# Work-area rows lent as extra gather slots at three places of a two-layer diffusion step

## The chip, the cores and the metric

One core of one Trainium2 chip runs the whole program. The metric is the device time of one execution in microseconds; lower is better. Engines: PE multiplies matrices, DVE (VectorE) and ACT (ScalarE) work on vectors, POOL (GpSimd) here only issues indirect loads, SP issues plain loads and stores.

## What is computed

Two layers over one context tile (128 tokens) and one latent sequence (256 tokens, two tiles), D = 1024. Each layer does, for the context and then for the latent tokens: modulation and norm, one input projection into three mixers (pooling, a two-way scan, differential attention), an output projection, and an expert retrieval. The retrieval is what the change touches:

```python
def peer_ffn(h, lp):
    q = (xt @ lp["peer_wq"]).reshape(n_tok, PEER_HEADS, 2, PEER_HALF)
    s = jnp.einsum("thmd,mhnd->thmn", q, lp["peer_keys"])
    v1, i1 = lax.top_k(s[:, :, 0], 16)
    v2, i2 = lax.top_k(s[:, :, 1], 16)
    ...
    top_s, pos = lax.top_k(cand_s, 16)
    idx = jnp.take_along_axis(cand_i, pos, axis=-1)
    g = jax.nn.softmax(top_s, axis=-1)
    ...
        act = jnp.einsum("td,thkd->thk", xb, u_tab[ib])
        return jnp.einsum("thk,thkd->td", jax.nn.gelu(act) * gb, v_tab[ib])
```

Every token picks 16 experts in each of 8 heads, so a tile of 128 tokens needs 128 picks of a row of 1024 numbers from table `peer_u` for each token, and 128 from `peer_v`.

## The kernel before, in words

**Steps.** The program is four steps k = 0 to 3: context and latent of layer 0, context and latent of layer 1. A context step has one tile, a latent step two. A step projects (weights come in chunks of 2 MB over SP's queue), mixes, projects out, and chooses its experts: PE computes queries ("pq") and score products ("ps", line 1002), DVE does the top-k.

**Gathers.** One "row" of the gather is one indirect load of 128 x 1024 numbers (512 KB): pick r of every token of a tile. There are 1536 of them in one list, `stream`, each named (kind, step, tile, pick). POOL issues them in that order at line 676. DVE takes the dot product of a U row with the tokens (line 1843); PE adds the weighted V rows (line 1057). Gathered rows of a step run beside the dense work of the next one, by a table of plans that sets, for every pause of the dense work, which rows DVE and PE take there (`gather_plans`, line 2003). `after_step[k]` is the number of the first row that is used once step k's dense work is over: 28, 288, 728 and 1056.

**Slots.** A row lands in a slot. Ten slots are the `ring`. More are lent for a range of row numbers, first <= n < last, as long as the place is free of its own tenant: seven in the work area beside the context step (rows 288 to 727, four of them to 767), eight in its left part (728 to 767), eight in the weight chunks' places `wring` (from 1024 on), sixteen over the whole work area (from 1056 on), and a few in `hn`, `mod_g` and `mod_norms`. Row n takes, of the slots free to it, the one least recently used (`slot_of`, `held_before`). The list `extra` holds the lent ranges.

**Waits.** Before row n POOL waits for the row that was in the slot to be used (the counters `u_used` and `v_used`), for the choice that names the rows, and at the first row of a lent range for the former tenant (`left_by`). PE, DVE and ACT use `st.L`, the work area `work`, for the dense work of a step; ACT writes the convolution's input `xraw` in `dense()`, lines 1159 to 1187.

Of the kernel before, what the change touches and what calls it, by code (L numbers as in the profile page):

```python
# [25 lines left out]
D = 1024  # L26
DB = D // P
# [13 lines left out]
CHUNK = 512  # L41
BANKS = 4
RING = 10
# [6 lines left out]
SHARE = 16  # L50
QUAD = 32
LENT_FROM, LENT_UNTIL = 16, 96
TURNED_FROM, TURNED_UNTIL = 28, 40
LAG = 19
GAP = 3
# [10 lines left out]
W_SLOTS = 2  # L66
# [74 lines left out]
class Marks:  # L141
# [11 lines left out]
    def after(self, name, *key):  # L153
        if not self.known:
            return self.sems[name], 1
        return self.sems[name], self.known[name, *key]
# [9 lines left out]
def build_pass(nc, io, where, known):  # L166
    jobs, events = known or ({}, {})
    stack = ExitStack()
    with stack:
# [9 lines left out]
        u_used = stack.enter_context(nc.semaphore("u_used"))  # L179
        v_used = stack.enter_context(nc.semaphore("v_used"))  # L180
# [17 lines left out]
        mod_norms = sb("mod_norms", 2 * CHUNK)  # L198
        mod_norm = [mod_norms[:, n * CHUNK:(n + 1) * CHUNK] for n in range(2)]
        n_const = sum(n for _, n in where.values())  # L200
        const = sb("const", n_const)
        par = sb("par", 520)
# [18 lines left out]
        def region(at, n):  # L221
            return work[:, at:at + n]
# [133 lines left out]
        def number(key):  # L356
            return jobs.get(key, 0)

        def bank(*key):
            return psum[number(key) % BANKS]  # L360
# [5 lines left out]
        def full(*key):  # L366
            return sems["psum_full", number(key) % BANKS], number(key) // BANKS + 1
# [27 lines left out]
        for st in steps:  # L395
            k, last = st.k, st.T - 1
# [12 lines left out]
            if k == 0:  # L409
                late = [(("mod", *which), ("mod", *which)) for which in MOD_LATE]  # L410
                chunks += late[:1] + [((name, 1), (name, 1, steps[1].T - 1)) for name in "qk"] + late[1:]
        chunk_no = {key: n for n, (key, _) in enumerate(chunks)}

        w_places = [held[:, :] for held in wring] + [region(10288, DB * CHUNK)]
# [15 lines left out]
        def chunk_used(n):  # L430
            key = chunks[n][1]
            return after("mod_used", *key[1:]) if key[0] == "mod" else full(*key)
# [17 lines left out]
        stream, after_step = [], {}  # L450
# [7 lines left out]
        row_no = {key: n for n, key in enumerate(stream)}  # L458
        slots = [held[:, :] for held in rows]
        extra = []  # L460

        def spare(views, first, last):
            extra.append((range(len(slots), len(slots) + len(views)), first, last))
            slots.extend(views)
# [6 lines left out]
        spare([wring[i][:, j * D:(j + 1) * D] for i in range(W_SLOTS) for j in range(DB * CHUNK // D)],  # L471
              row_no["u", STEPS - 1, 0, 0], len(stream))
        spare([region(i * D, D) for i in range(16)], after_step[STEPS - 1], len(stream))
        lent = len(slots)
        lent_from, turned_from, lent_until, turned_until = {}, {}, {}, {}
        for k in (1, 3):
# [26 lines left out]
        def used_by(kind, n):  # L503

            return sum(key[0] == kind for key in stream[:n])
# [139 lines left out]
        @block.gpsimd  # L645
        def _(pool):
            for n, (kind, k, t, r) in enumerate(stream):
                col = (steps[k].X + t) * PICKS
                if kind == "u" and r == 0:

                    pool.wait_ge(*after("indexed", k, t, 0))
                if kind == "u" and k == 0 and r == PARTS[1][0] * TOPK:

                    pool.wait_ge(*after("indexed", k, t, 1))
                if kind == "v" and r == 0:

                    pool.wait_ge(*after("picked", k, t))
                if held_before[n] is None and slot_of[n] in (0, 4):
                    pool.wait_ge(*chunk_used(w_last[3 + slot_of[n] // 4]))
                if n in left_by:  # L660
                    pool.wait_ge(*after(*left_by[n]))
                if n == lent_from[1]:
                    pool.wait_ge(*after("h_kept", 0, 0))
                if n == turned_from[1]:
                    pool.wait_ge(*full("hT1", 1, 1, 1))
                if n == lent_from[3]:
                    pool.wait_ge(*after("mod_whole", "next"))
                    pool.wait_ge(*after("x_new", 1, 1))
                    pool.wait_ge(*after("h_kept", 2, 0))
                if n == turned_from[3]:  # L670
                    pool.wait_ge(*full("hT1", 3, 1, 1))
                if held_before[n] is not None:
                    before = stream[held_before[n]]
                    pool.wait_ge(u_used if before[0] == "u" else v_used, used_after[before])
                table, at = (io["peer_u"], idx) if kind == "u" else (io["peer_v"], vidx)
                nc.gpsimd.indirect_dma_start(  # L676
                    slots[slot_of[n]], None, table,
                    bass.IndirectOffsetOnAxis(ap=at[:, col + r:col + r + 1], axis=0))\
                    .then_inc(row_landed[slot_of[n]], 16)
# [3 lines left out]
        def _(pe):  # L683
# [350 lines left out]
            def gather(kind, k, t, i):  # L1034
                if kind == "v" and t == 0 and i == (PICKS - SHARE) // UNIT:

                    pe.wait_ge(*taken("modr", "last"))
                    widen(steps[k], 5, "mod_g2")
                if kind != "v":
                    return  # L1040
                if i == 0 and ("v", k, t, 0) != first_v:

                    pe.wait_ge(*after("acc_free", *previous_tile(steps, k, t)))
                r = i * UNIT
                if r % SHARE == 0:

                    pe.wait_ge(*after("vw", k, t, r // SHARE))
                w = vw_of(k, t, r // SHARE)
                for pair in (0, 2):
                    two = [row("v", k, t, r + j) for j in (pair, pair + 1)]  # L1050
                    for _, landed, count in two:
                        pe.wait_ge(landed, count)
                    for half in range(2):
                        for j in (pair, pair + 1):
                            at = (r + j) % SHARE * QUAD
                            lane = QUAD * ((j + 2 * half) % 4)
                            ins = mm(acc[half][lane:lane + QUAD, :], w[:, at:at + QUAD],  # L1057
                                     two[j - pair][0][:, half * CHUNK:(half + 1) * CHUNK], start=(r == 0), stop=(r + 4 == PICKS))
                            if half:
                                ins.then_inc(v_used, 1)  # L1060
# [5 lines left out]
        def _(act):  # L1066
# [30 lines left out]
            def carry(dst, src, *key, scale=1.0):  # L1097
                act.wait_ge(*full(*key))
                A(dst, src, ACT.Copy, scale=scale).then_inc(*take(*key))  # L1099

            def middle_tap(st, b):
                act.wait_ge(*full("xb", st.k, b))
                A(st.L.conv[:, b, 0:st.N], bank("xb", st.k, b)[:, 0:st.N], ACT.Identity, scale=conv_w[:, b, 2:3],
                  bias=conv_b[:, b:b + 1])
# [57 lines left out]
            def dense(st):  # L1162
                k, T, N = st.k, st.T, st.N
# [4 lines left out]
                for t in range(T):  # L1168
                    carry(dtraw[:, 8 * t:8 * t + 8], bank("dt", k, t)[:, 0:8], "dt", k, t)
                act.wait_ge(*after("par_in", st.layer))  # L1170
                for b in (4, 5):
                    middle_tap(st, b)
                    carry(st.L.xraw[:, b, 2:2 + N], bank("xb", k, b)[:, 0:N], "xb", k, b)
# [166 lines left out]
            act.wait_ge(*after("cond_in"))  # L1340
            A(cond[:, :], cond[:, :], ACT.Silu).then_inc(*mark("cond_ready"))
            run_beside(steps, plans, modulation_first, opening, tile_ahead, dense, gather)


# [814 lines left out]
```

## Time and profile before

| what | value |
|---|---|
| median of 3 runs | 2750.08 us (2749.76 to 2753.48) |
| the profiled execution | 2758.0 us |
| its span | 2756.1 us |
| mean granted TensorE clock | 0.712 |
| PE, DVE, POOL busy | 55%, 56%, 53% of the span |
| moved by DMA | 969.43 MB, mean 352 GB/s |

The span is the time from the first to the last recorded instruction of the profiled execution, and all times of the trace are in microseconds from its start. The views used below are: the page (busy time of an engine, the load of a queue, the chain of work that ended last), the windows (busy time of each engine and load of the DMA engines in a stretch), the waits of an engine by releaser, the timeline (one line for an instruction or a run of the same, with the idle time ahead of it and what ended it), and the chain in order of time. In a timeline, `[24.16 <-DVE dots L1843]` says that the engine was idle for 24.16 us and that DVE's instruction at line 1843 released it.

### The profile page before, as it was taken

To read this page: it belongs to the slowest core of one execution; us is meant where nothing else is said; L and a number is where in the kernel's file an instruction comes from. 1 tells how busy PE (TensorE), PEld (TensorE's weight loads), DVE (VectorE), ACT (ScalarE), POOL (GpSimd) and SP (SyncE) were. 2 spreads that over 40 slices of the span, in tenths; PEclk is the share of its full clock that TensorE was granted. 3 is DMA by queue.
4 is the path that set the end of the run, shared out by engine and by line. 5 is a ranking of instruction groups with operands and counts; after the bars stand their busy time and mean duration, and the time that the engine had idled before them with its cause. 6 is when DMAs were issued, how large, how long until landed. Compare 5 with 4: busy or idle time off the path is not lost.

```text
span 2756.1 us, 20652 instructions
## 1 busy us (share of the span) xinstructions
PE 1521.5 (55%) x6676; PEld 675.7 (25%) x6676; DVE 1539.9 (56%) x4131; ACT 271.5 (10%) x667; POOL 1455.6 (53%) x1540
## 2 busy tenths in 40 slices
PE   6897758786224554556447676868400344452466
PEld 2463423460012210113312342354000010010012
DVE  0359863756876546564370866574795844445501
ACT  1321222010000110100000132111000000000000
POOL 0005444526466566666556635544746666666664
PEclk9998876886566665567778787978655565556568
DMA  9979987979699999999979988977969999999997
GB/s 369 411 311 376 407 324 261 343 306 349 248 388 414 411 407 355 368 412 410 401 273 360 372 339 319 354 298 279 366 254 379 351 360 382 375 359 373 387 351 266
DMA packets 238045, 969.43 MB, mean 352 GB/s; under 512 B 26314, under 2 KB 28746, under 8 KB 227954
## 3 DMA queue, kind: packets, MB, share of 16 engines
q0 software_dynamic: 221184, 805.40, 76.3%
q1 hardware_dynamic: 16754, 162.71, 14.6%
q8 instruction: 54, 0.88, 0.1%
q14 instruction: 53, 0.43, 0.0%
HBM read 964.87 MB, written 3.15 MB: 351 GB/s over the span
## 4 chain that ended last, share of the span: by engine, by line
DVE 26%; PE 26%; issue 18%; POOL 11%; another core or an unknown queue 9%; DMA 7%; ACT 3%; SPq 0%; DVEq 0%; ACTq 0%
PE acc L1057 10%; PE psum L1011 6%; DVE ring L1843 6%; POOL work L676 5%; POOL ring L676 4%; DVE work L1843 2%; DVE work L1432 2%; DMA ring<-peer_v_in,vidx 2%; PE psum L767 2%; POOL wring L676 2%; DVE work L1429 1%; PE psum L777 1%; DMA ring<-peer_u_in,idx 1%; PE psum L987 1%
## 5 line engine op out<-in xcount | busy, mean ns | idle before, releaser
L676 POOL DMA_INDIRECT ring<-peer_u_in,idx x435 | 410.6, 944 | 522.4 <-DVE idx L1535 207.3
L1843 DVE CUSTOM_DVE_ANT_0 ring<-ring,h_kept 128x1024 f32<-128x1024 f32 x435 | 512.1, 1218 | 176.1 <-DMA ring<-peer_u_in,idx 126.6
L676 POOL DMA_INDIRECT ring<-peer_v_in,vidx x423 | 405.6, 959 | 370.2 <-PE acc L1057 134.6
L1057 PE MATMUL acc<-ring,vw 128*32 128x512 f32 x1528 | 336.5, 829 | 244.6 <-DMA ring<-peer_v_in,vidx 127.9
L1057 PE MATMUL acc<-work,vw 128*32 128x512 f32 x696 | 157.9, 751 | 297.5 <-DVE vw L1824 171.3
L1843 DVE CUSTOM_DVE_ANT_0 work<-work,h_kept 128x1024 f32<-128x1024 f32 x198 | 236.2, 1219 | 136.5 <-DMA work<-peer_u_in,idx 86.0
L676 POOL DMA_INDIRECT work<-peer_v_in,vidx x232 | 217.8, 939 | 112.8 <-issue 64.0
L676 POOL DMA_INDIRECT work<-peer_u_in,idx x198 | 186.1, 940 | 92.1 <-issue 52.9
L1011 PE MATMUL psum<-work,wring 128*128 128x256 f32 (+1 forms) x896 | 183.2, 365 | 63.9 <-issue 61.6
L767 PE MATMUL psum<-wring,work 128*128 128x512 f32 (+1 forms) x432 | 176.2, 564 | 43.7 <-DMA wring<-w_in_in 23.7
L1011 PEld LDWEIGHTS psum<-work,wring 128*128 128x128 f32 x896 | 157.9, 214 | 91.7 <-issue 73.7
L1057 PEld LDWEIGHTS acc<-ring,vw 128*32 128x32 f32 x1528 | 59.4, 130 | 470.5 <-issue 440.4
L1099 ACT ACTIVATE work<-psum 128x512 f32<-128x512 f32 (+3 forms) x224 | 92.8, 428 | 673.8 <-remote 270.1
L1057 PEld LDWEIGHTS acc<-work,vw 128*32 128x32 f32 x696 | 34.8, 125 | 398.3 <-issue 349.2
L767 PEld LDWEIGHTS psum<-wring,work 128*128 128x128 f32 x432 | 82.7, 208 | 138.2 <-issue 106.0
L1429 DVE MAX8 work<-work 128x8 f32<-128x128 f32 (+1 forms) x288 | 52.7, 253 | 99.4 <-ACT work L1099 85.4
L1057 PE MATMUL acc<-ring,work 128*32 128x512 f32 x164 | 67.7, 789 | 72.8 <-issue 56.0
L1843 DVE CUSTOM_DVE_ANT_0 wring<-wring,h_kept 128x1024 f32<-128x1024 f32 x68 | 81.1, 1219 | 43.9 <-DMA wring<-peer_u_in,idx 28.7
L676 POOL DMA_INDIRECT wring<-peer_u_in,idx x68 | 64.5, 948 | 47.9 <-DVE dots L1843 28.1
L987 PE MATMUL psum<-wring,work 128*128 128x512 f32 x192 | 87.7, 617 | 2.6 <-ACT work L1270 2.6
L755 PE MATMUL psum<-const,hn 128*128 128x128 f32 x96 | 18.2, 354 | 119.5 <-DVE hn L1417 85.5
L777 PE MATMUL psum<-work,wring 128*128 128x256 f32 (+1 forms) x288 | 63.9, 382 | 29.3 <-ACT work L1099 16.0
(243 smaller groups left out, 2062.3 us busy)
## 6 DMA issues: line engine op xcount, KB each, us to landing
wring<-w_in_in SPq DMA_DIRECT2D x17, 2048.0 KB
wring<-peer_wq_in SPq DMA_DIRECT2D x14, 2048.0 KB
wring<-mod_w_in SPq DMA_DIRECT2D x10, 2048.0 KB
ring<-mod_w_in SPq DMA_DIRECT2D x9, 2048.0 KB, 11.8
wring<-w_out_in SPq DMA_DIRECT2D x8, 2048.0 KB
work<-mod_w_in SPq DMA_DIRECT2D x5, 2048.0 KB, 14.1
ring<-peer_u_in,idx POOLq DMA_INDIRECT x435
ring<-peer_v_in,vidx POOLq DMA_INDIRECT x423
```

Source lines behind the costliest of these rows:

```text
L676: nc.gpsimd.indirect_dma_start(slots[slot_of[n]], None, table, bass.IndirectOffsetOnAxis(ap=at[:, col + r:col + r + 1], axis=0))\
L755: ins = tr(p[:, i * P:(i + 1) * P], hn[st.X + t][:, b * P:(b + 1) * P], ident)
L767: ins = mm(p[:, 0:n], st.L.hT[0][:, b, t * P:(t + 1) * P], w[:, b, slot:slot + n], start=(b == 0), stop=(b == DB - 1))
L777: ins = mm(p[:, 0:st.N], w[:, b, i * P:(i + 1) * P], st.L.hT[0][:, b, 0:st.N], start=(b == 0), stop=(b == DB - 1))
L987: ins = mm(p[:, :], st.L.catT[:, b, t * P:(t + 1) * P], chunk("wo", k, cc)[:, b, :], start=(b == 0), stop=(b == DB - 1))
L1011: ins = mm(p[:, 0:N], chunk("wq", k, b // 4)[:, kb, (b % 4) * P:(b % 4 + 1) * P], st.L.hT[1][:, kb, 0:N], start=(kb == 0), stop=(kb == DB ...
L1057: ins = mm(acc[half][lane:lane + QUAD, :], w[:, at:at + QUAD], two[j - pair][0][:, half * CHUNK:(half + 1) * CHUNK], start=(r == 0), stop= ...
L1099: A(dst, src, ACT.Copy, scale=scale).then_inc(*take(*key))
L1429: d(V.max(top[:, b * TOPK + 8 * r:b * TOPK + 8 * r + 8], values[:, b * width:(b + 1) * width]))
L1432: d(V.max_index(index[:, b * TOPK + 8 * r:b * TOPK + 8 * r + 8], top[:, b * TOPK + 8 * r:b * TOPK + 8 * r + 8], values[:, b * width:(b + 1 ...
L1843: V.tensor_tensor_reduce(held, held, h_kept[:, :], 1.0, 0.0, ALU.mult, ALU.add, dots[:, dots_at(k, t) + r:dots_at(k, t) + r + 1]).then_inc ...
```

## The change

Three windows of extra slots are added to `extra`. The slots are the existing places in the work area, so no memory is added.

- From row `row_no["v", k - 1, 0, 80]`, the V row 80 of the context tile that step k works beside, to `after_step[k]`: for k = 1 (rows 208 to 287) eight slots, two of the seven beside the context step and six of the eight on the left; for k = 3 (rows 976 to 1055) four of the sixteen.
- For rows 768 to 783, the first sixteen U rows of step 2: five of the slots on the left.

POOL waits at rows 208 and 976 until the last score product of the step's second tile is done. ACT, in steps 2 and 3, waits before it writes `xraw` until all rows before 288, or before 784, have been used.

```diff
+SCORED_FROM, BEGUN_UNTIL = 80, 16
...
+        in_beside, in_left, in_all = RING, RING + 7, RING + 7 + 8 + W_SLOTS * DB * CHUNK // D
+        scored = {k: row_no["v", k - 1, 0, SCORED_FROM] for k in (1, 3)}
+        begun = row_no["u", 2, 0, BEGUN_UNTIL]
+        extra.append((range(in_beside, in_beside + 2), scored[1], after_step[1]))
+        extra.append((range(in_left + 2, in_left + 8), scored[1], after_step[1]))
+        extra.append((range(in_left + 2, in_left + 7), row_no["u", 2, 0, 0], begun))
+        extra.append((range(in_all + 4, in_all + 8), scored[3], after_step[3]))
+        lent_by_step = {2: after_step[1], 3: begun}
...
+                if n == scored[1]:
+                    pool.wait_ge(*full("ps", 1, 1, 3))
+                if n == scored[3]:
+                    pool.wait_ge(*full("ps", 3, 1, 3))
...
                 act.wait_ge(*after("par_in", st.layer))
+                if k in lent_by_step:
+
+                    act.wait_ge(u_used, used_by("u", lent_by_step[k]))
+                    act.wait_ge(v_used, used_by("v", lent_by_step[k]))
```

The order in which rows are loaded and used stays as it is; what moves is where they land. Two places show it, both on POOL, where one line is a run of rows into one buffer; `ring` is the ten slots, `work` the work area, `wring` the weight chunks' places, `hn`, `mod_g` and `mod_norms` others that are lent. The line of the load is 676 before and 689 in the change.

Step 1, from row 240 or so: the last V rows of the context tile and the first U rows of the latent step. Before:

```order
L676 DMA hn<-peer_v_in,vidx 128x1024
L676 DMA mod_g<-peer_v_in,vidx 128x1024
L676 DMA ring<-peer_v_in,vidx 128x1024 x32
L676 DMA ring<-peer_u_in,idx 128x1024 x32
L676 DMA work<-peer_u_in,idx 128x1024 x7
```

The same place now:

```order
L689 DMA ring<-peer_v_in,vidx 128x1024 x10
L689 DMA work<-peer_v_in,vidx 128x1024 x8
L689 DMA ring<-peer_v_in,vidx 128x1024 x2
L689 DMA ring<-peer_u_in,idx 128x1024 x8
L689 DMA work<-peer_u_in,idx 128x1024 x8
L689 DMA ring<-peer_u_in,idx 128x1024 x10
L689 DMA work<-peer_u_in,idx 128x1024 x11
```

The 32 U rows from row 256 on, which all went round in the ten ring slots, now go round in eighteen, eight of them in the work area.

Step 3, the last V rows of the second context tile and the first U rows of the last latent step. Before:

```order
L676 DMA ring<-peer_v_in,vidx 128x1024 x8
L676 DMA wring<-peer_u_in,idx 128x1024 x8
L676 DMA ring<-peer_u_in,idx 128x1024 x2
L676 DMA mod_norms<-peer_u_in,idx 128x1024
L676 DMA ring<-peer_u_in,idx 128x1024 x8
L676 DMA wring<-peer_u_in,idx 128x1024 x8
```

The same place now:

```order
L689 DMA work<-peer_v_in,vidx 128x1024
L689 DMA wring<-peer_u_in,idx 128x1024 x8
L689 DMA work<-peer_u_in,idx 128x1024 x3
L689 DMA ring<-peer_u_in,idx 128x1024 x4
L689 DMA mod_norms<-peer_u_in,idx 128x1024
L689 DMA ring<-peer_u_in,idx 128x1024 x6
L689 DMA work<-peer_u_in,idx 128x1024
L689 DMA wring<-peer_u_in,idx 128x1024 x8
```

Nineteen slots lay between a row of the weight chunks' places and the next row into the same place; now 23 do, four of them in the work area.

## Rows read from the trace of the kernel before

**Rows 1.** The page: DMA queue (packets, MB, share), and the chain by engine.

```profile
q0 software_dynamic: 221184, 805.40, 76.3%
...
DVE 26%; PE 26%; issue 18%; POOL 11%; another core or an unknown queue 9%; DMA 7%; ACT 3%; SPq 0%; DVEq 0%; ACTq 0%
```

**Rows 2.** Windows: us, PE, PEld, DVE, ACT, POOL busy (x), PEclk, DMA share, GB/s.

```profile
700.00:750.00 50.00, 9.40 (x44) 1.42 (x36) 39.88 (x146) 1.54 (x4) 17.98 (x20) 0.50 0.57 205
750.00:800.00 50.00, 8.99 (x20) 4.65 (x21) 40.17 (x76) 2.90 (x8) 35.12 (x38) 0.53 1.02 403
...
1500.00:1550.00 50.00, 35.52 (x103) 13.99 (x102) 31.32 (x59) 5.24 (x12) 30.61 (x33) 0.79 0.88 330
...
2050.00:2100.00 50.00, 0.00 (x0) 0.00 (x0) 37.53 (x64) 0.00 (x0) 37.64 (x41) 0.50 1.03 410
```

**Rows 3.** Waits of POOL: us in total, times, longest us.

```profile
POOL ring L676 <- DVE dots L1843: 228.4, 75, 24.2
```

**Rows 4.** Timeline of POOL, 744 to 851: start us, us, what [idle <-releaser].

```profile
744.32 0.94 POOL L676 DMA_INDIRECT ring<-peer_u_in,idx  x1 [24.16 <-DVE dots L1843]
...
808.04 0.94 POOL L676 DMA_INDIRECT ring<-peer_u_in,idx  x1 [0.31 <-issue]
...
850.68 0.94 POOL L676 DMA_INDIRECT work<-peer_u_in,idx  x1 [1.27 <-DVE dots L1843]
```

**Rows 5.** Timeline of DVE, 802 to 873.

```profile
802.81 1.22 DVE L1843 CUSTOM_DVE_ANT_0 ring<-ring,h_kept 128x1024 f32<-128x1024 f32 x1
...
849.19 1.22 DVE L1843 CUSTOM_DVE_ANT_0 work<-work,h_kept 128x1024 f32<-128x1024 f32 x1
...
872.38 1.22 DVE L1843 CUSTOM_DVE_ANT_0 ring<-ring,h_kept 128x1024 f32<-128x1024 f32 x1 [4.23 <-DMA ring<-peer_u_in,idx]
```

**Rows 6.** The chain in order of time, 742 to 929: start us, us, what.

```profile
742.82 1.22 DVE ring L1843
...
854.44 1.13 DVE work L1843
855.85 0.94 POOL work L676
...
908.12 20.46 DMA ring<-peer_u_in,idx
```

**Rows 7.** Timeline of POOL, 1500 to 1575.

```profile
1522.04 0.94 POOL L676 DMA_INDIRECT ring<-peer_u_in,idx  x1 [6.14 <-DVE dots L1843]
...
1574.82 0.93 POOL L676 DMA_INDIRECT hn<-peer_u_in,idx  x1 [6.79 <-DVE dots L1843]
```

**Rows 8.** The chain, 1540 to 1604, and two rows of DVE's and PE's timelines.

```profile
1540.25 33.56 another core or an unknown queue
...
1573.32 1.22 DVE L1843 CUSTOM_DVE_ANT_0 hn<-hn,h_kept 128x1024 f32<-128x1024 f32 x1
...
1603.61 14.00 PE L767 MATMUL psum<-wring,work 128*128 128x512 f32 x32 [2.67 <-DMA wring<-w_in_in]
```

**Rows 9.** Timeline of POOL, 2031 to 2153.

```profile
2031.53 0.94 POOL L676 DMA_INDIRECT wring<-peer_u_in,idx  x1 [27.13 <-DVE dots L1843]
...
2152.20 0.94 POOL L676 DMA_INDIRECT work<-peer_u_in,idx  x1 [6.22 <-DVE dots L1843]
```

**Rows 10.** Timeline of DVE, 2071 to 2088.

```profile
2071.13 1.22 DVE L1843 CUSTOM_DVE_ANT_0 work<-work,h_kept 128x1024 f32<-128x1024 f32 x1
...
2087.26 1.22 DVE L1843 CUSTOM_DVE_ANT_0 work<-work,h_kept 128x1024 f32<-128x1024 f32 x1 [1.31 <-issue]
```

**Rows 11.** Timelines of PE and POOL at row 976.

```profile
1886.47 4.73 PE L1002 MATMUL psum<-work 128*128 128x128 f32 x40 [0.47 <-ACT work L1099]
...
1906.23 0.93 POOL L676 DMA_INDIRECT ring<-peer_v_in,vidx  x1 [0.30 <-issue]
```

**Rows 12.** Timelines of DVE (row 783) and PE, step 3.

```profile
1537.67 1.22 DVE L1843 CUSTOM_DVE_ANT_0 ring<-ring,h_kept 128x1024 f32<-128x1024 f32 x1
...
1560.27 0.17 PE L767 MATMUL psum<-wring,work 128*128 128x8 f32 x1 [0.49 <-issue]
```

## The prediction, made before the change was run

> **What bounds the kernel now.** I read the page first [rows 1]. No engine is busy for 60% of the span, the gather queue (q0, the indirect loads of POOL) holds its share of the DMA engines for 76.3% of it, and the chain that ended last is spread over DVE and PE (26% each), issue, POOL and DMA. So there is no one bound: a saving counts only in a stretch where the chain goes over what is saved. The windows [rows 2] show which stretches those are. While POOL feeds the queue the DMA engines are full (750 to 800: 1.02, 403 GB/s; 2050 to 2100: 1.03, 410 GB/s); in 700 to 750 they are at 0.57. The waits of POOL [rows 3] say why: for 228.4 us in 75 waits it has no slot to write, because DVE has not yet taken the dot products of the U rows in them; the longest is 24.2 us. The change gives slots at three of those places, so each place is read by itself: POOL's timeline for the hole and for where POOL is stopped next, DVE's for what releases the slot, the chain for what the end depends on meanwhile.
>
> **Unit prices.** Undisturbed, POOL starts a row every 1.24 us: 0.94 busy, 0.30 idle (the start of the row at 744.32 ends 0.94 later, the next follows 0.30 us behind it [rows 4]). At the 403 GB/s of the full window a row of 524,288 bytes takes 1.30 us, so POOL's own pace nearly fills the engines and one slot is worth at most about 1.24 us of transfer moved ahead. DVE takes a row each 1.14 us (1.22 each, overlapped [rows 5]).
> The Trainium skill ("DMA: Bandwidth & Descriptors", section "Where 436 GB/s comes from") puts the limit of loads from HBM at about 358 GB/s for a core. By that, as an estimate, a row costs 1.46 us and the eight rows below 11.7 us in place of 9.9. The windows do not agree: they move 403 and 410 GB/s, so the rows' price is kept.
>
> **Part 1, eight more slots from row 208 to 288 (latent step 1).** The V rows 208 to 255 gain nothing, since POOL is not short of slots there for more than a few us and PE waits for landings, not issues; I cost them at 0. The U rows of the second tile's stream start at 256. Now POOL issues ten, then stands 24.16 us until DVE has read row 256 at 742.82 [rows 4, 6]. With eighteen slots it issues eight more in the hole: 8 x 1.24 = 9.9 us of transfers go into engines that are 43% empty. That fits: 9.9 is less than 24.16.
> What is that worth at the end? From 742.82 to 854.44 the chain is DVE row after row [rows 6]; it finds its rows landed, so nothing moves there. From row 288 both kernels have the same 17 slots, so POOL's lead is cut back where a slot comes free late. Counting through the slots, row 313 takes the place of row 296, which DVE reads at 802.81 and leaves at 804.03 [rows 5]; POOL issues it at 808.04 now [rows 4]. So of 9.9 us of lead at most 808.04 - 804.03 - 0.3 = 3.7 survive row 313. Row 341 (850.68) is issued 1.27 us after POOL was ready, when DVE's row that began at 849.19 ends at 850.41: the lead of POOL is 0 there. But the engines have been full since about 750, and 3.7 us more of their work is done by then. From 855.85 the chain is POOL's issues and then a landing of 20.46 us at 908.12 [rows 6], and DVE waits 4.23 us for a row at 872.38 [rows 5]: that stretch is bound by the queue's backlog, and a backlog shorter by 3.7 us shows in full. **-3.7 us.** Bounds: 0 (if the DVE rows between, in the same order, take the lead back), and -9.9 (if slots come free earlier as well).
>
> **Part 2, five more slots at rows 768 to 783 (change to the second context tile).** POOL stands 6.14 us before row 778 at 1522.04 [rows 7], in engines at 0.88 in that window [rows 2]. The five slots fill this. But at row 815 POOL waits 6.79 us again, until 1574.82, for the slot whose row DVE reads at 1573.32 behind the rotation of queries and keys: the lead ends in a longer wait there. Meanwhile the chain is PE's input projection and the weight chunks of SP's queue: 33.56 us from 1540.25 for a wait on weights, then PE's 14.00 us at 1603.61 [rows 8]. The gather queue is not empty before that under either kernel, so the chunk keeps its share. **0**; bounds 0 and -6.1.
>
> **Part 3, four more slots from row 976 to 1056 (latent step 3).** The hole is 27.13 us, to 2031.53 [rows 9], so 4 x 1.24 = 5.0 us go into it. Behind it, POOL is stopped again at 2152.20, after 6.22 us, for DVE [rows 9]; from there it issues to the end with no stop for a slot, and the end hangs on that. So the lead of 5.0 is turned into a wait of about 11 before 2152.20 unless DVE gets there sooner, which it does not: its rows there are slow of themselves (next part). **0**; bounds 0 and -5.0.
>
> **Added waits.** POOL waits at rows 208 and 976 for the last score product of the second tile. The tighter one is row 976: the PE group at 1886.47 ends at 1891.20, and POOL comes there at 1906.23 [rows 11], 15 us later. If PE came later than POOL, all rows behind would be late; it doesn't. ScalarE waits, before it writes the convolution's input in steps 2 and 3, until all rows that could lie there are read. In step 3 row 783 is read by DVE at 1537.67, and the product that ScalarE carries before the wait begins at 1560.27 [rows 12]; 22 us lie between, and in step 2 the distance is larger. **0**.
>
> **Sum.** -3.7 + 0 + 0 + 0 = -3.7. The profiled execution took 2758.0 us (its span 2756.1), which would be 2754.3. The median of the runs is 2750.08, 7.9 us under the profiled one, and gives **2746.4 us**. A change within 0.2%, 5.5 us, cannot be told from none here; -3.7 is within.
>
> **Rivals.**
> *A, the leads are kept.* POOL's later stops at 808, 850 and 2152 depend on when DVE is done, and DVE itself idles before single rows for a reason that the profile shows only as "issue": from 2076 on a row each 2.79 us, with 1.31 idle ahead of it (the row at 2087.26), where just before, at 2071.13, none is idle [rows 10]. If this idling is tied to the landings of that time, or is absent in an unprofiled run, DVE releases sooner. Then part 1 gives up to -9.9 and part 3 -5.0; with part 1 whole and part 3 none the time is 2740.2, with both 2735.2; with -3.7 and -5.0 it is 2741.4. For it: the DMA engines are nearly the bound from 2050 to the end, and 12 rows more fall into idle engines. Against: the releases at 850.41 and 2152 are rows of the trace.
> *B, slower.* The eight and four rows put the engines into full load earlier, and DVE's slowed spell could be the price of full load. One slowed row costs 2.79 - 1.14 = 1.65 us [rows 10]. The place is DVE's run of U rows after 2031.53, where four rows' worth of transfers start ahead; the point from which it decides is four more slowed rows than now: 6.6 us longer and above the 5.5 that tell, while part 1's 3.7 is also lost if the rows that DVE reads from 788 us on suffer the same. 2750.1 + 6.6 = 2756.7. For it: the spell falls in the window with 1.03 [rows 2]. Against: rows at 2060 to 2075 are not slow under the same load.
> The Trainium skill ("Runtime: NRT & Kernel Launch", section "Instruction fetch mechanics") says that an engine's instructions are fetched ahead of it and that this is mostly hidden; by that rule a full DMA is no cause for idling on the engine and B would have no mechanism, 0 in place of 6.6. The idle of 1.31 us stands in the trace, and nothing there names its cause.
> *C, nothing at all.* The added slots get used (the order shows it), but DVE takes all lead back before 855: 2750.1. For it: POOL's lead is 0 at 850.68 by the same count that gives 3.7 before it.
>
> **From these to the numbers.** The forecast (part 1 alone, -2 to -5.5) gets 0.38; A 0.42; C 0.10; B 0.10. A is as large because it holds three separate chances; each of its outcomes lies at a different time, so -3.7 remains the likeliest single one. Faster by over 0.2%: A, 0.42. Within: the forecast and C, 0.48. Slower: B, 0.10. The range reaches down to 2737, which leaves out A's last cases (0.08), and up to 2753, which leaves out most of B (0.09); the bounds -3.7 - 5.0 and 0 lie in it. The forecast's own range is 2744.6 to 2748.
>
> **What the changed profile would show.** The hole at 720 to 744 begins about 10 us later and is 14 us; the window 700 to 750 moves about 4 MB more. Row 313 is issued 3 to 4 us sooner, right at a release by DVE, row 341 at its old time, and DVE's wait at 872 falls from 4.23 to about 0.5. The hole before 1522 is gone and that before 1574 is about 12 us. The hole before 2031 is 22 us and that before 2152 about 11. The prediction is wrong if the stops at 850 and 2152 come earlier by more than the chain does, if POOL waits at rows 208 or 976 for PE, or if DVE's slow spell grows or shrinks by more than four rows.

## The result and the profile after

The change makes the kernel **slower: ratio 1.0063, 95% interval [1.0046, 1.0080]** (medians of 26 runs each, 2774.37 us against 2757.81 us for the kernel before in the same sessions; the ratio leaves out one execution of the change that took 3604.06 us). The profiled execution took 2776.1 us, span 2774.2, against 2758.0 and 2756.1.

The page of the changed kernel, in the order of [rows 1]; the line of the loads is 689 now and that of the dot products 1860:

```profile
q0 software_dynamic: 221184, 805.40, 75.8%
...
issue 30%; PE 25%; DVE 23%; POOL 8%; another core or an unknown queue 6%; DMA 6%; ACT 2%; SPq 0%; DVEq 0%; ACTq 0%; POOLq 0%
```

As many packets and bytes as before, but "issue" has 30% of the chain where it had 18%: more of it is time in which an engine waited for nothing that the profile shows. (The chain is one path, and others can be nearly as late; the places below are what counts.)

POOL's timeline after, against [rows 4, 9]:

```profile
760.38 0.94 POOL L689 DMA_INDIRECT ring<-peer_u_in,idx  x1 [34.34 <-DVE dots L1860]
...
859.85 0.94 POOL L689 DMA_INDIRECT work<-peer_u_in,idx  x1 [6.55 <-DVE dots L1860]
...
2057.44 0.93 POOL L689 DMA_INDIRECT wring<-peer_u_in,idx  x1 [33.67 <-DVE dots L1860]
...
2172.70 0.94 POOL L689 DMA_INDIRECT work<-peer_u_in,idx  x1 [6.44 <-DVE dots L1860]
```

The two holes should have shrunk from 24 and 27 us to 14 and 22. They grew to 34.34 and 33.67, though more rows are issued ahead of them. What ends them is DVE's first U row, and that comes 16 us later than before (742.82 in [rows 6]):

```profile
758.88 1.22 DVE L1860 CUSTOM_DVE_ANT_0 ring<-ring,h_kept 128x1024 f32<-128x1024 f32 x1
```

So the loss is in the top-k of the second tile, ahead of the place where the prediction began to look. The windows of 10 us there, of the kernel before:

```profile
680.00:690.00 10.00, 7.34 (x32) 1.35 (x28) 9.19 (x66) 0.00 (x0) 5.67 (x7) 0.66 0.96 349
690.00:700.00 10.00, 5.45 (x29) 0.83 (x32) 6.67 (x43) 1.09 (x2) 6.17 (x7) 0.74 0.98 367
...
710.00:720.00 10.00, 2.74 (x16) 0.73 (x12) 6.29 (x41) 0.00 (x0) 7.56 (x9) 0.50 0.95 337
```

and of the change:

```profile
680.00:690.00 10.00, 9.40 (x32) 1.99 (x28) 5.25 (x31) 1.63 (x4) 7.56 (x9) 0.50 1.02 413
690.00:700.00 10.00, 4.99 (x17) 0.84 (x9) 1.85 (x9) 0.00 (x0) 4.97 (x6) 0.67 1.03 409
...
710.00:720.00 10.00, 0.00 (x0) 0.00 (x0) 2.59 (x16) 0.00 (x0) 7.56 (x9) 0.50 1.02 405
```

The third group of each line is DVE: 9 instructions in the 10 us from 690, where 43 ran before, and 16 from 710. Its timeline shows how:

```profile
712.26 0.29 DVE L1449 FIND_INDEX8 work<-work 128x8 uint32<-128x128 f32 x1
712.46 0.07 DVE L1449 MATCH_VALUE_LOAD work<-work 128x8 f32 x1
...
716.54 0.29 DVE L1449 FIND_INDEX8 work<-work 128x8 uint32<-128x128 f32 x1 [1.31 <-issue]
716.75 0.07 DVE L1449 MATCH_VALUE_LOAD work<-work 128x8 f32 x1
717.94 0.29 DVE L1449 FIND_INDEX8 work<-work 128x8 uint32<-128x128 f32 x1 [1.10 <-issue]
719.34 0.09 DVE L1449 MATCH_VALUE_LOAD work<-work 128x8 f32 x1 [1.10 <-issue]
```

These are the index searches of the top-k, in a run without any wait of their own. They start 0.06 to 0.2 us apart, and then 0.7 or 1.4 us apart, with up to 1.3 us of "issue" ahead: the same spells as DVE's slow U rows in [rows 10], but on instructions of 0.1 to 0.3 us each, so that a pair of together 0.3 us takes 1.4 to 2.8 us. I call such a stretch a spell. And POOL's timeline shows what differs:

```profile
662.19 0.94 POOL L689 DMA_INDIRECT work<-peer_v_in,vidx  x1 [2.71 <-remote]
...
700.93 0.93 POOL L689 DMA_INDIRECT ring<-peer_u_in,idx  x1 [4.43 <-remote]
...
723.86 0.94 POOL L689 DMA_INDIRECT ring<-peer_u_in,idx  x1 [3.38 <-remote]
```

Between these rows POOL issues each 1.24 us without a break: from 662.19 to 696.5 and from 700.93 to 720.5. With ten slots in the ring it had to stop three times in this stretch, for 2 to 3 us each:

```profile
683.92 0.94 POOL L676 DMA_INDIRECT ring<-peer_v_in,vidx  x1 [2.63 <-PE acc L1057]
...
695.72 0.93 POOL L676 DMA_INDIRECT ring<-peer_v_in,vidx  x1 [1.95 <-PE acc L1057]
...
708.05 0.94 POOL L676 DMA_INDIRECT ring<-peer_u_in,idx  x1 [2.48 <-PE acc L1057]
```

Ahead of the first of these stops POOL had run without a break for 25 us, from 656.53, and a spell had just begun: two slow steps, at 682.90 and 683.61. The stop ended it there. In the change the spell goes on for 12 us, from 687.5 to 700.2. The idle itself is bound to POOL's runs all through the trace of the kernel before: of DVE's 2061 short instructions (under 0.4 us) during a POOL load or within 2 us behind one, 37 have 0.5 to 1.5 us of "issue" ahead; of the 930 others, 2.

**The measure used below.** From each trace I take four distances in us. *Top-k 1*: from the start of the last score product of step 1's second tile (PE, line 1002 of the kernel before, the last of the group at 612.74, there 617.2) to DVE's first U row of the step (742.8). *Rows 1*: from that row to DVE's 128th U row. *Top-k 3*: the same as the first in step 3 ([rows 11] has the group; 1890.9 to 2030.0). *Rows 3*: from the first U row of step 3 to the 81st. They are free of what a trace gained or lost earlier, which differs by some 15 us between executions. Each is read from one execution. In the kernels that leave a stretch alone it varies by itself: top-k 1 from 123.3 to 125.6 (120.3 in `plain`), rows 1 from 252.8 to 258.9, top-k 3 from 137.8 to 142.3, rows 3 from 132.5 to 135.4. Smaller differences than these say nothing.

| kernel | top-k 1 | rows 1 | top-k 3 | rows 3 | ratio to before |
|---|---|---|---|---|---|
| before | 125.6 | 252.9 | 139.1 | 135.0 | 1 |
| the change | 147.1 | 244.1 | 152.2 | 129.6 | 1.0063 [1.0046, 1.0080] |
| part1 | 147.2 | 246.1 | 140.3 | 134.8 | 1.0063 [1.0037, 1.0089] |
| part2 | 123.7 | 258.1 | 138.7 | 134.7 | 0.9992 [0.9966, 1.0017] |
| part3 | 125.6 | 254.5 | 148.4 | 129.1 | 1.0013 [0.9990, 1.0037] |
| late | 134.4 | 249.2 | 144.2 | 129.6 | 1.0002 [0.9981, 1.0024] |
| paced | 135.0 | 243.6 | 141.8 | 134.3 | 1.0014 [0.9994, 1.0033] |
| narrow | 142.9 | 247.2 | 142.3 | 135.0 | one run |
| plain | 120.3 | 258.9 | 139.0 | 135.4 | one run |
| shift | 143.5 | 253.4 | 138.5 | 134.5 | one run |
| count | 143.4 | 248.6 | 142.1 | 132.5 | one run |
| held1 | 128.1 | 248.7 | 137.8 | 134.3 | 0.9972 [0.9949, 0.9995] |
| held3 | 123.3 | 252.8 | 127.4 | 134.8 | 0.9959 [0.9937, 0.9980] |
| held | 132.3 | 249.0 | 132.6 | 129.5 | 0.9930 [0.9904, 0.9956] |

For the change this gives +21.5 - 8.8 in step 1 and +13.1 - 5.4 in step 3, some +20 in all, where its span is 18.1 us longer. No ratio is read from the four kernels that ran once: `narrow` took 2742.53 us, `plain` 2740.44 and `shift` 2745.08 beside a median of 2733.57 for the kernel before, `count` 2746.96 beside 2729.42.

### The profile page after: what moved, and what is told of

Read it like the earlier page. It is cut to its first block, busy times and chain, and to the rows that moved or that the text cites. A ratio compares the mean times of both kernels' runs of the same rounds, so it can differ in the third digit from the quotient of the medians.

```text
span 2774.2 us, 20654 instructions
## 1 busy us (share of the span) xinstructions
PE 1558.6 (56%) x6676; PEld 687.6 (25%) x6676; DVE 1540.8 (56%) x4131; ACT 271.7 (10%) x667; POOL 1455.2 (52%) x1540
## 4 chain that ended last, share of the span: by engine, by line
issue 30%; PE 25%; DVE 23%; POOL 8%; another core or an unknown queue 6%; DMA 6%; ACT 2%; SPq 0%; DVEq 0%; ACTq 0%; POOLq 0%
PE acc L1070 8%; PE psum L1024 6%; DVE ring L1860 6%; DVE work L1860 3%; POOL work L689 3%; POOL ring L689 3%; PE psum L790 3%; DMA ring<-peer_v_in,vidx 2%; PE psum L780 2%; DVE work L1449 1%; POOL wring L689 1%; DVE wring L1860 1%; DMA work<-peer_v_in,vidx 1%; DVE work L1446 1%
## 5 line engine op out<-in xcount | busy, mean ns | idle before, releaser
L689 POOL DMA_INDIRECT ring<-peer_u_in,idx x415 | 391.0, 942 | 493.2 <-DVE idx L1552 205.3
L1860 DVE CUSTOM_DVE_ANT_0 ring<-ring,h_kept 128x1024 f32<-128x1024 f32 x415 | 487.7, 1218 | 134.5 <-DMA ring<-peer_u_in,idx 107.7
L689 POOL DMA_INDIRECT ring<-peer_v_in,vidx x392 | 374.5, 955 | 345.8 <-PE acc L1070 122.9
L1070 PE MATMUL acc<-work,vw 128*32 128x512 f32 x852 | 224.5, 771 | 338.9 <-DVE vw L1841 165.2
L1860 DVE CUSTOM_DVE_ANT_0 work<-work,h_kept 128x1024 f32<-128x1024 f32 x220 | 261.7, 1219 | 159.5 <-DMA work<-peer_u_in,idx 87.8
L689 POOL DMA_INDIRECT work<-peer_v_in,vidx x267 | 253.5, 949 | 156.5 <-issue 72.9
L689 POOL DMA_INDIRECT work<-peer_u_in,idx x220 | 207.6, 943 | 96.4 <-issue 62.2
L1070 PEld LDWEIGHTS acc<-work,vw 128*32 128x32 f32 x852 | 46.5, 127 | 491.4 <-issue 490.1
L1070 PE MATMUL acc<-work 128*32 128x512 f32 x216 | 73.4, 795 | 74.6 <-issue 55.7
```

The lines of the kernel that those rows point to most:

```text
L689: nc.gpsimd.indirect_dma_start(slots[slot_of[n]], None, table, bass.IndirectOffsetOnAxis(ap=at[:, col + r:col + r + 1], axis=0))\
L1860: V.tensor_tensor_reduce(held, held, h_kept[:, :], 1.0, 0.0, ALU.mult, ALU.add, dots[:, dots_at(k, t) + r:dots_at(k, t) + r + 1]).then_inc ...
```

## The experiments

### The three parts by themselves, and the slots lent later

Each of `part1`, `part2` and `part3` keeps one part of the change, with its own waits. `part1`:

```diff
-        extra.append((range(in_left + 2, in_left + 7), row_no["u", 2, 0, 0], begun))
-        extra.append((range(in_all + 4, in_all + 8), scored[3], after_step[3]))
-        lent_by_step = {2: after_step[1], 3: begun}
+        lent_by_step = {2: after_step[1]}
```

> Only the eight slots of step 1 are lent. Theory (T): with eight slots more, POOL is no longer stopped every few rows between row 208 and 255, the DMA engines stay at a share of 1.02 or more for tens of us, and DVE's short top-k instructions get idle time named issue ahead of them (1.31 us each, as at 716.54 in the profile of the change). Then row 264 is read by DVE some 15 to 20 us later than before, and about 8 us of it are left in step 2 (+0.3% of the whole). Rival (R1): the loss comes from slots that are given back late, so POOL would show longer waits for PE or DVE between 630 and 720; then DVE's idle in the top-k would be unchanged. Rival (R2): the spells fall by chance in one execution; then this run's row 264 stands within 5 us of before and the time is the same.

Ratio 1.0063: this part alone costs what the whole change costs. Top-k 1 is 147.2, 21.6 longer than before. POOL is not kept back by late slots: between 660 and 714 it stops once, for 4.61 us, so R1 falls, and with the same spells in two kernels R2 as well.

```diff
-        extra.append((range(in_beside, in_beside + 2), scored[1], after_step[1]))
-        extra.append((range(in_left + 2, in_left + 8), scored[1], after_step[1]))
-        extra.append((range(in_all + 4, in_all + 8), scored[3], after_step[3]))
```

> Only the five slots at rows 768 to 783 are lent; no top-k stands beside them. T: DVE gets its rows some 6 us earlier between 1540 and 1560, and that is lost again by the wait at row 815: within 0.2% of before. R: the more crowded gather queue makes the weight chunk that PE waits for at 1543 and 1603 land later, 3 to 4 us in all, as in the profile of the change (from +10 to +14 us against before across that stretch): +0.13%.

Ratio 0.9992 [0.9966, 1.0017]: nothing that can be told, as forecast; the +0.13% of the rival lies inside the interval and is not ruled out either.

```diff
-        extra.append((range(in_beside, in_beside + 2), scored[1], after_step[1]))
-        extra.append((range(in_left + 2, in_left + 8), scored[1], after_step[1]))
-        extra.append((range(in_left + 2, in_left + 7), row_no["u", 2, 0, 0], begun))
```

> Only the four slots of step 3 are lent. T: as in part 1, the top-k of the second tile (1930 to 2010) loses 10 to 14 us to idle named issue under a DMA share of 1.02, and since POOL issues to the end from there with few stops, most of it stays: +0.3 to +0.5%. R1: no idle in the top-k and a gain of up to 5 us.

The top-k loses 9.3 us, where 10 to 14 were expected, but 5.9 come back in the rows behind it (129.1 against 135.0), so 3.4 are left: +0.12% of 2758, and 1.0013 [0.9990, 1.0037] was measured, which cannot be told from 1. I had expected most of it to stay.

`late` is the whole change with the slots lent from the first U row on:

```diff
-        scored = {k: row_no["v", k - 1, 0, SCORED_FROM] for k in (1, 3)}
+        scored = {k: row_no["u", k, 0, 0] for k in (1, 3)}
```

> All three parts, but the slots of the latent steps are lent only from the first U row of the step (256 and 1024) on, when PE's accumulation of the V rows and most of the top-k are over; the rows 208 to 255 and 976 to 1023 stay paced by the ring as before. T: the loss comes from the unpaced V rows beside the top-k, so most of it goes: row 264 is read within 5 us of before, and the time is within 0.2% of before or up to 0.3% faster. R: the loss comes from the eight and four U rows that are loaded ahead; then this is as slow as the change, +0.6%.

Ratio 1.0002. So the slots for the V rows are what makes the change slower, not the rows loaded ahead. But a spell is still there, now in the U rows' run (windows of `late`):

```profile
700.00:710.00 10.00, 2.28 (x20) 0.51 (x12) 1.85 (x16) 0.00 (x0) 7.56 (x9) 0.84 0.98 364
710.00:720.00 10.00, 0.00 (x0) 0.00 (x0) 2.49 (x10) 0.00 (x0) 5.91 (x7) 0.50 1.02 411
```

Top-k 1 is 8.8 longer than before, and rows 1 is 3.7 shorter (249.2 against 252.9); in step 3 it is 5.1 longer and 5.3 shorter. With the interval of the ratio, from -0.2 to +0.2%, a small loss in step 1 is not ruled out.

### What starves DVE: bytes, place, or POOL's unbroken run

I had put the spells down to full DMA engines, since they stood in windows of 1.02 and more. Four kernels test that. `narrow` is `part1` with half the bytes in rows 208 to 287, so its outputs are not those of the program:

```diff
+                wide = D
+                if scored[1] <= n < after_step[1]:
+                    wide, table = D // 2, table.rearrange("r (h n) -> (r h) n", h=2)
                 nc.gpsimd.indirect_dma_start(
-                    slots[slot_of[n]], None, table,
+                    slots[slot_of[n]][:, 0:wide], None, table,
```

> The kernel with the eight slots of step 1 alone, but the rows 208 to 287 load 512 numbers of a row in place of 1024 (the other half is not loaded, and other halves are picked). POOL issues as many loads as before; the bytes are half. T1 (full DMA engines starve DVE): the share stays under 0.9 from 640 to 720, and the idle of 1.31 us named issue is gone from the top-k; DVE reaches row 264 15 to 20 us sooner than with the slots alone. T2 (POOL's unbroken issuing disturbs DVE, whatever the loads carry): the spells stay.

**My theory T1 falls here.** The DMA engines are at 0.69 and DVE runs 8 instructions in 10 us:

```profile
680.00:690.00 10.00, 3.09 (x4) 0.38 (x3) 1.55 (x8) 0.60 (x1) 5.69 (x6) 0.60 0.69 199
```

```profile
684.61 0.09 DVE L1448 MATCH_VALUE_LOAD work<-work 128x8 f32 x1 [1.10 <-issue]
686.01 0.30 DVE L1448 FIND_INDEX8 work<-work 128x8 uint32<-128x128 f32 x1 [1.31 <-issue]
```

`plain` is the opposite, full engines with POOL as before:

```diff
+                    if k == 2:
+                        sp.wait_ge(*full("ps", 1, 1, 3))
+                        sp.wait_ge(v_used, used_after["v", 0, 0, 108])
+                        for i, at in enumerate((4096, 5120, 6144, 7168, 8192, 9216)):
+                            load(region(at, D), io["peer_u"][i * P:(i + 1) * P, :], "fw_in", "extra", i)
+                        sp.wait_ge(*after("fw_in", "extra", 5))
                     load_params(layer)
```

> The kernel before, with six plain loads of 512 KB over SP's queue added from about 683 us on, beside the top-k of the second tile (3.1 MB, 7.8 us at 403 GB/s; what they load is not used). Slots and POOL's order are as before. T1: the engines reach 1.02 between 683 and 705 and DVE's short instructions idle there, 5 to 10 us in all. T2 (it is the gather queue): no such spell, the top-k ends as before within 2 us.

The engines are at 1.03 for 30 us and DVE runs 66 instructions in the 10 us from 690 (the 14 of the last line are mostly long ones, 9.62 us busy):

```profile
680.00:690.00 10.00, 3.87 (x16) 0.46 (x16) 7.31 (x51) 0.28 (x1) 6.78 (x8) 0.50 1.03 415
690.00:700.00 10.00, 3.95 (x20) 0.57 (x24) 8.28 (x66) 0.00 (x0) 4.17 (x5) 0.50 1.03 407
700.00:710.00 10.00, 4.31 (x20) 0.84 (x20) 9.62 (x14) 0.00 (x0) 7.66 (x6) 0.50 1.03 408
```

Top-k 1 is the shortest of all, 120.3, 5.3 less than before, where T2 had said within 2. POOL stops for 1.94 us before 691.48 and for 3.43 us before 699.58 (4.17 us busy in the window from 690); that the plain loads slow PE's V rows and so keep its slots is my reading, not tested. So full engines do not starve DVE while POOL stops now and then; `narrow` has the spell without full engines.

`paced` keeps the new places of `part1` but holds POOL as the ring held it:

```diff
+                if scored[1] <= n < row_no["u", 1, 0, 0]:
+                    pool.wait_ge(v_used, used_after[stream[n - 12]])
```

> The eight slots of step 1 alone, but POOL waits ahead of each V row from 208 to 255 until the V row 12 places before it is used, as the ring made it wait before; the rows still land in the new places. T: the spells go and the time is within 0.2% of before. R (the place in the work area matters, since the top-k works beside it): the spells stay, +0.6%.

Ratio 1.0014 [0.9994, 1.0033], top-k 1 135.0 like `late`: the place of the V rows in the work area costs nothing that can be told, POOL's run does. The spells are not all gone, as T had it: a short one stands at 669.1, which POOL's stop before 672.17 ends, and one at 701.9 in the run of the U rows, as in `late`. Top-k 1 is 9.4 longer than before.

`shift` asks whether the start of a spell hangs on blocks of fetched instructions:

```diff
+            for i in range(64):
+                V.memset(wv[:, i:i + 1], 0.0)
```

> The eight slots of step 1 alone, with 64 short DVE instructions added at the very start, so that the instructions of the top-k stand elsewhere in the blocks in which instructions are fetched. If the idle comes from late blocks, the spells (680 to 695 and 711 to 717) begin at another instruction of the program, 64 earlier or at another block; if it comes from what the instructions do, they begin at the same ones.

In `part1` spells begin at DVE's recorded instructions 1234 and 1312, in `shift` at 1302 and 1378, that is at 1238 and 1314 without the 64 added ones: within four instructions of the same places of the program. Fixed blocks of instructions are not what sets the start.

What may is seen when I count, for each spell, DVE's recorded instructions since POOL's last break of 0.9 us or more. I take as its start the first idle of 0.4 to 1.6 us with two more such among the next five instructions. In the top-k of the second tiles this gives 48 to 70 instructions over 7 to 28 us (53 and 62 in `part1`, 61 and 58 in the change, 53 in `narrow`, 65 in `paced`, 57 in `shift`). In step 1's rows it gives 67 to 70 over 37 to 38 us, in step 3's 74 to 86 over 43 to 50 us. It is not one number: where a run of POOL follows closely on another, as the one from 639.7 in `part1`, the spell comes after 10 to 36, and in the top-k of step 1's first tile after 39 or 40, 10 us behind a stop, in nine of the kernels, the kernel before among them. The time since the stop varies more, from 4 to 50 us. It looks like a store of some tens of instructions that is filled only while POOL pauses, with a trickle of about one per 1.4 us beside; that is a picture that orders the counts, not one that is shown. `count` adds 24 instructions inside such a run:

```diff
+                if k == 1 and t == 0:
+                    for i in range(24):
+                        d(V.memset(hot[0][:, i:i + 1], 0.0))
```

> The eight slots of step 1 alone, as in part1, with 24 short DVE instructions (memsets of one column, some 2 us in all) added behind the choice of the first tile, inside the unbroken run of POOL in which the spell of part1 falls (POOL's run from 660.0, spell from 682.7, at the fifth index search of the second tile). S (a store of instructions that is used up): the spell begins about 24 instructions earlier in the program, before or among the sixteen MAX8 ahead of the index searches. Rival (time since POOL's break, or the index search itself): it begins at the same index searches, or 2 us later against the program. Of part1 one execution was looked at, so a single look decides here only if the place moves by more than some ten instructions.

The memsets themselves meet the first idle, 4.12 us stand ahead of an instruction soon behind them that in `part1` has 0.03, and the regular spell begins among the MAX8, some 15 instructions of the program earlier than in `part1`:

```profile
667.91 0.47 DVE L1557 MEMSET work<- 128x1 f32 x21
668.98 0.11 DVE L1557 MEMSET work<- 128x1 f32 x3 [0.60 <-issue]
673.20 0.17 DVE L1560 COPY small<-work 128x8 f32<-128x8 f32 x1 [4.12 <-issue]
...
682.30 0.29 DVE L1442 MAX8 work<-work 128x8 f32<-128x128 f32 x1 [1.10 <-issue]
```

That speaks for the count and against the time since the stop (14 us to the first idle here, 23 in `part1`) or the kind of instruction; but it is 15 of the 24 expected by the regular spell, and more than 24 by the first idle, in one execution of each.

### A version that uses this

If the number of DVE's instructions in POOL's unbroken run counts, POOL's rows belong beside DVE's long instructions. `held1` is `part1` with the late slots, and row 266 held until DVE has reached the wide products of the top-k (2.3 us each); `held3` is the kernel before with row 1030 held likewise and no slots added; `held` is `late` with both. In DVE's code a line notes the count of steps there, and POOL waits for it (`held1`; for `held3` the step is 3 and the row the seventh):

```diff
+                M.reached["hot", k, t] = done[0]
                 for m in range(2):
                     rank = half_f[m]...
...
+                if n == row_no["u", 1, 0, 0] + 10:
+                    pool.wait_ge(sems["v_step"], M.known["hot", 1, 1] if M.known else 1)
```

> The eight slots of step 1 alone, lent from the first U row (256) on, and POOL holds row 266 until DVE has reached the wide products of the top-k, behind its short instructions (about 723). Theory now (S): DVE has some 50 instructions in store; while POOL issues rows without a break it gets only about one more each 1.4 us, so a spell begins 50 to 70 DVE instructions after POOL's last break and ends some us behind the next break. Then the spell at 711 to 721 of the variant with the late slots is gone, row 264 is read as early as before, and the lead of eight rows shows: rows 300 to 400 come 5 to 9 us sooner than before, -0.2 to -0.3%. Rival (my forecast of part 1): the lead is worth 3.7 us, -0.13%.

> The kernel before, in which POOL holds row 1030, the seventh U row of step 3, until DVE has reached the wide products of the second tile's top-k (about 2010). No slots are added. S: the spell at 1990 to 2003 of the kernel before (8.7 us of idle) is gone, DVE begins the U rows 8 us sooner, and since all 19 rows still fit ahead of that, the end comes 4 to 8 us sooner, -0.15 to -0.3%. Rival: fewer rows ahead, the queue starts later, and the end, which hangs on the queue from 2046 on, is later by up to 10 us.

> All three parts with the slots of the latent steps lent from the first U row on, and both holds of POOL (rows 266 and 1030). S: both gains add up, -0.4 to -0.6%. Rival: within 0.2% of before.

All three are faster: 0.9972, 0.9959 and 0.9930, each with an interval under 1. `held1` is within what S said, `held3` and `held` gain 0.1% more. The last is 0.7% under the kernel before and, each taken against it, 1.3% under the change. `held3` stops POOL once and adds nothing, and top-k 3 falls from 139.1 to 127.4. Windows of the kernel before, at the end of that top-k:

```profile
1980.00:1990.00 10.00, 3.74 (x16) 0.30 (x15) 3.58 (x32) 0.00 (x0) 7.50 (x8) 0.50 0.94 353
1990.00:2000.00 10.00, 0.00 (x0) 0.00 (x0) 3.13 (x11) 0.00 (x0) 7.54 (x8) 0.50 1.02 413
```

and of `held3`, with the row of POOL that was held and the first one after the next hole:

```profile
1960.00:1970.00 10.00, 6.58 (x28) 0.92 (x32) 6.97 (x61) 0.00 (x0) 6.54 (x7) 0.50 0.96 336
1970.00:1980.00 10.00, 1.16 (x8) 0.00 (x0) 6.65 (x32) 0.00 (x0) 2.28 (x3) 0.50 0.68 261
```

```profile
1979.59 2.87 POOL L678 DMA_INDIRECT wring<-peer_u_in,idx  x1 [7.36 <-DVE work L1514]
...
2006.42 0.94 POOL L678 DMA_INDIRECT wring<-peer_u_in,idx  x1 [8.10 <-DVE dots L1846]
```

POOL stands 7.36 us, DVE works through its short instructions meanwhile, and POOL still has all its rows issued 8.10 us before DVE frees a slot.

## Why the prediction was wrong

The forecast was 3.7 us less; measured was 0.63%, some 17 us, more.

- **The V rows 208 to 255, "I cost them at 0": wrong, and the step that failed.** That POOL has nothing to gain there was right, but I asked only what the slots bring, not what POOL's brief stops, which they remove, had been giving. They let DVE's instructions through. `part1` against `late` and `paced` prices it: top-k 1 at 147.2 against 134.4 and 135.0, 12 to 13 us, and the ratio at 1.0063 against 1.0002 and 1.0014.
- **The eight U rows ahead, -3.7: the sign right in the rows, the way there wrong, and a cost missing.** The mean of rows 1 is 255.4 in the five kernels without the slots and 247.1 in the eight with them, `shift` (253.4) aside: some 8 us, between my 3.7 and the bound of 9.9. But I had said that between 742.82 and 854.44 DVE finds its rows landed and nothing moves there. Something does: the kernel before has a spell in that stretch, from 781.79 to 802.80, which I had not read. In `part1` POOL, eight rows ahead, runs out of slots sooner and stands 5.65 us before 799.22, and the spell there is over after 5 us (792.9 to 797.7). DVE reads its 64th row 81.2 us after the first, against 91.8, so all of the gain is there before the stretch from 872 on in which I placed it. Row 313 is issued 9.9 us sooner against DVE's first row (3 to 4 forecast), row 341 9.8 sooner (0 forecast). Against that stand 8.8 us of spell in the top-k (`late`), of which the forecast had none. That the stop ends the spell is read from the traces, not tested there. Two lines of the kernel before and one of `part1`:

```profile
781.79 0.16 DVE L1379 SCALAR_TENSOR_TENSOR small<-root,small 128x1 f32<-128x1 f32 x1 [1.20 <-DVE root L1373]
...
801.39 1.22 DVE L1843 CUSTOM_DVE_ANT_0 ring<-ring,h_kept 128x1024 f32<-128x1024 f32 x1 [1.30 <-issue]
```

```profile
799.22 0.94 POOL L685 DMA_INDIRECT work<-peer_u_in,idx  x1 [5.65 <-DVE dots L1856]
```

- **Part 2, 0: right,** as far as 0.9992 [0.9966, 1.0017] can tell.
- **Part 3, 0: wrong in both terms, though their sum is small.** The lead of 5.0 us is kept (rows 3 at 129.1 to 129.6 with the slots, 132.5 to 135.4 without), since POOL's wait at 2152, which I let swallow it, did not grow (6.44 after, 6.22 before; I had said 11); and the top-k pays 9.3 for it.
- **Added waits, 0: right.** POOL's issue of rows 208 and 976 has 0.30 and 0.31 us of idle ahead of it in the trace of the change.
- **Rival B, slower, 0.10:** it named DVE's spells and put the price of one at 1.65 us, but placed them in the U rows after 2031 and tied them to full DMA engines. In the top-k an instruction of 0.1 to 0.3 us pays up to 1.3. Had I priced the spell where DVE's instructions are shortest, 15 slowed ones there would already have given some 15 us. In the rows themselves nothing grew.
- The Trainium skill's rule against B ("Runtime: NRT & Kernel Launch", section "Instruction fetch mechanics": fetch is mostly hidden) did not help: idle of 10 us and more stands between instructions that wait for nothing. Whether fetching causes it, no run here shows. `shift` speaks against fixed blocks, and no packet of the two instruction queues takes over 1.7 us in the traces of the kernel before and of the change; how long one was waited for is not recorded.

**What stays open:** what the store is, if it is one. Shown is that the loss goes when POOL's stops are given back (`paced`, `late`) and turns into a gain with longer ones (the holds), and that the spells come with long unbroken runs of indirect loads and need neither full engines nor all the bytes (`narrow`); full engines alone do not bring them (`plain`). That they move with the number of DVE's instructions rests on `count`, one execution. Not told apart are POOL's own work and the packets of its queue: `narrow` has as many loads as `part1`, and the spells end not with POOL's last load but 2 to 4 us later, about when the queue has run empty (in the change the load ends at 696.5, the last slow step is at 700.2, and the DMA share falls from 1.02 to 0.40 at 701). Not tried was another kind of work on POOL in place of the loads. Nor can these runs tell whether an execution without any recording has the same spells, since the span of each of them was recorded.

## What to carry to other kernels

A brief stop of a queue that issues indirect loads can be worth more than the slot that would remove it: before lending buffers, look at what the other engines do in that time. Where a long run of gathers stands beside a dense sequence of short VectorE instructions, look for "issue" idle of about 0.7 and 1.4 us, and move the gathers beside long instructions by a wait on VectorE's progress. A hole in a queue is then the place to move rows into, not only to prefetch more.

## What the runs showed of the hardware that was not expected

- Beside POOL's unbroken indirect loads (one each 1.24 us), DVE gets through some 50 to 70 short instructions in the second tiles' top-k (39 or 40 in the first's) and then starts one only each 0.7 or 1.4 us, until 2 to 4 us after POOL's last load ahead of a stop; with half the bytes the same (53).
- Full DMA engines alone (1.03, 407 to 415 GB/s for 30 us, POOL stopping twice) do not slow DVE's short instructions: 66 of them in 10 us.
- Two POOL loads beside wide DVE products took 2.87 and 1.90 us in place of 0.94 (`held3`, 1979.59 and 1982.76). The Trainium skill ("SBUF — State Buffer", section "Who interferes with whom") says that a VectorE instruction with two inputs in SBUF takes its second one over a read port that it shares with GpSimd, and so contends with what GpSimd reads; the 2.87 us beside a product of 2.2 us agree with that. It would slow single instructions, and does not account for spells that begin only after some tens of them.
